# Strassen's seven products for half of the K tiles of 20 feed-forward input groups

## The diff under test

In groups 1 to 10 of both feed-forward inputs the K tiles are taken in fours. The first two of each four form a 2 by 2 by 2 block problem (two K tiles, two token tiles, gate and up columns), done with seven products (Strassen, in Winograd's form) in place of eight; the other two are multiplied as before. The four sums of x blocks (s) are made once per feed-forward; the four sums of weight blocks (t) are made by VectorE for every four units, rounded by ScalarE and their low parts made by VectorE. GpSimd makes all low parts of the weight units of these groups. The first product of a group lies in one accumulator bank, three others in the other banks of PSUM's second half, and VectorE puts the eight banks together (`combine`, `combine_banks`); both halves of PSUM are in use in every group. The hidden activations are transposed into SBUF and split into high and low parts only in the output stage. Core of the diff, new functions whole:

```diff
+    KH = KD // 2
+    PAIRS = KH // 2
+    PAIRED = {f"ffn{f}_in{g}": (f - 1) * (FG - 1) + g - 1 for f in (1, 2) for g in range(1, FG)}
+    K_ORDER = [k for i in range(PAIRS) for k in (i, KH + i, PAIRS + i, KH + PAIRS + i)]
+    S1, S2, S3, S4 = range(4)
+    T1, T2, T3, T4 = range(4)
 
...
-    pool_units = [*range(UNIT0["ffn1_in0"] + 7, UNIT0["ffn1_in0"] + 15, 2), *range(UNIT0["mix_out0"] + 5, done("mix_out0"), 2),
+    pool_units = [*(UNIT0["ffn1_in0"] + k for k in (7, 9, 11, 12, 13, 14, 15)),
+                  *range(UNIT0["ffn1_in1"], UNIT0["ffn1_out0"] + 6), *range(UNIT0["mix_out0"] + 5, done("mix_out0"), 2),
                   *range(UNIT0["mix_out1"] + 1, done("mix_out1"), 2), *range(UNIT0["q0"] + 5, UNIT0["q0"] + 13, 2),
-                  *(UNIT0[name] + k for name in ("k1", "v0") for k in (5, 7, 8, 10, 12, 14))]
+                  *(UNIT0[name] + k for name in ("k1", "v0") for k in (5, 7, 8, 10, 12, 14)),
+                  *range(UNIT0["ffn2_in0"] + 12, UNIT0["ffn2_out0"] + 6)]
...
+    hidT = put("hidT", [P, KF, SEQ], F32, at=big)
+    hidT_lo = put("hidT_lo", [P, KF, SEQ], F32R, at=big)
+    hidT_hi = put("hidT_hi", [P, KF, SEQ], F32R, at=big + KF * KB)
+    x_sum = put("x_sum", [P, 2, PAIRS, SEQ], F32, at=big + (KF - 8) * KB)
+    t_sum = put("t_sum", [P, 2, 4, BLK], F32, at=big + KF * KB)
+    t_lo = put("t_lo", [P, 2, 4, BLK], F32R, at=big + KF * KB)
+    t_hi = put("t_hi", [P, 2, 4, BLK], F32R, at=big + (KF + 16) * KB)
+    s_sum = put("s_sum", [P, 4, PAIRS, P], F32, at=big + (KF + 32) * KB)
+    s_lo = put("s_lo", [P, 4, PAIRS, P], F32R, at=big + (KF + 32) * KB)
...
+        UNIT = [(name, K_ORDER[k] if name in PAIRED else k) for name, n in groups for k in range(n)]
+
+        def pair_unit(n):
+
+            g = n // PAIRS
+            return UNIT0[f"ffn{1 + g // (FG - 1)}_in{1 + g % (FG - 1)}"] + 4 * (n % PAIRS)
 
...
+            def low_paired(f):
+
+                for g in range(1, FG):
+                    name = f"ffn{f}_in{g}"
+                    for i in range(PAIRS):
+                        u = UNIT0[name] + 4 * i
+                        pool.wait_ge(t_summed, PAIRED[name] * PAIRS + i + 1)
+                        low(u, BLK)
+                        low_units((u + 1, u + 2, u + 3))
+
...
-            def hi_units(unit0, k0, k1):
+            def hi_units(unit0, k0, k1, width=GW):
 
                 for k in range(k0, k1):
                     u = unit0 + k
                     act.wait_ge(raw_loaded[u % RAW], 16 * (u // RAW + 1))
                     if u >= RING:
                         act.wait_ge(unit_used, u - RING + 1)
-                    nc.scalar.activation(w_hi[:, u % RING, :], raw[:, u % RAW, :], ACT.Copy).then_inc(hi_ready, 1)
+                    nc.scalar.activation(w_hi[:, u % RING, 0:width], raw[:, u % RAW, 0:width],
+                                         ACT.Copy).then_inc(hi_ready, 1)
...
+            def t_high(n):
+
+                act.wait_ge(t_summed, n + 1)
+                nc.scalar.activation(t_hi[:, n % 2, :, :], t_sum[:, n % 2, :, :], ACT.Copy).then_inc(t_rounded, 1)
+
+            def s_high(f):
+
+                act.wait_ge(s_summed, f)
+                nc.scalar.activation(s_hi[:, :, :, :], s_sum[:, :, :, :], ACT.Copy).then_inc(s_rounded, 1)
+
+            def copy_first(f, g):
+
+                name = f"ffn{f}_in{g}"
+                act.wait_ge(unit_used, done(name) - 2)
+                act.wait_ge(staged, STAGED[f"ffn{f}_in{g - 1}"] + TOK)
+                nc.scalar.activation(scratch[:, 0:BLK], bank(1, 0, BLK), ACT.Copy).then_inc(first_copied, 1)
+
+            def silu_sum(f, g, t):
+
+                act.wait_ge(combined, 8 * PAIRED[f"ffn{f}_in{g}"] + 5 + 2 * t)
+                half = scratch[:, t * BLK:(t + 1) * BLK]
+                nc.scalar.activation(half, half, ACT.Silu, scale=rstd[:, t:t + 1]).then_inc(silu_ready, 1)
+
+            def hid_high(f, n):
+
+                act.wait_ge(hid_turned, (f - 1) * FG + n // 2 + 1)
+                nc.scalar.activation(hidT_hi[:, 2 * n:2 * n + 2, :], hidT[:, 2 * n:2 * n + 2, :],
+                                     ACT.Copy).then_inc(hid_rounded, 1)
+
             def ffn_in(f, norm):
-                u0 = UNIT0[f"ffn{f}_in0"]
                 act.wait_ge(rstd_ready, NORM[norm] + 1)
-                for i in range(FG // 2):
-                    for j in range(2):
-                        unit0 = i * (2 * KD) + (u0 + (1 + j) * KD)
-                        hi_units(unit0, 0, 4)
-                        silu(j, unit0)
-                        hi_units(unit0, 4, 11)
-                        hi_plain(hidT_hi, i * 8 + 4 * j, j, 2, turned, i * 4 + (TURN[f"ffn{f}_in0"] + 2 * j))
-                        hi_units(unit0, 11, KD)
+                for g in range(1, FG):
+                    u0 = UNIT0[f"ffn{f}_in{g}"]
+                    for i in range(PAIRS):
+                        u = u0 + 4 * i
+                        hi_units(u, 0, 1, BLK)
+                        if i == 0 and g > 1:
+                            copy_first(f, g - 1)
+                        hi_units(u, 1, 2)
+                        t_high(PAIRED[f"ffn{f}_in{g}"] * PAIRS + i)
+                        hi_units(u, 2, 3)
+                        if i == 0 and g == 1:
+                            silu(0, u0)
+                        elif i == 0:
+                            silu_sum(f, g - 1, 0)
+                        hi_units(u, 3, 4)
+                        if i == 0 and g > 1:
+                            silu_sum(f, g - 1, 1)
 
             def ffn_out(f):
-                last = f"ffn{f}_in{FG - 1}"
                 u0 = UNIT0[f"ffn{f}_out0"]
-                hi_units(u0, 0, 4)
-                silu(SET[last], u0)
-                hi_units(u0, 4, 11)
-                hi_plain(hidT_hi, 4 * (FG - 1), SET[last], 2, turned, TURN[last])
-                hi_units(u0, 11, KF)
+                hi_units(u0, 0, 1)
+                copy_first(f, FG - 1)
+                hid_high(f, 0)
+                hi_units(u0, 1, 2)
+                hid_high(f, 1)
+                hi_units(u0, 2, 3)
+                silu_sum(f, FG - 1, 0)
+                hid_high(f, 2)
+                hi_units(u0, 3, 4)
+                silu_sum(f, FG - 1, 1)
+                for n in range(3, KF // 2):
+                    hid_high(f, n)
+                    hi_units(u0, n + 1, n + 2)
+                hi_units(u0, KF // 2 + 1, KF)
 
...
+            def t_add(n):
+
+                a = pair_unit(n)
+                b = a + 1
+                dve.wait_ge(raw_loaded[a % RAW], 16 * (a // RAW + 1))
+                dve.wait_ge(raw_loaded[b % RAW], 16 * (b // RAW + 1))
+                if n >= 2:
+                    dve.wait_ge(unit_used, pair_unit(n - 2) + 2)
+                b11, b12 = raw[:, a % RAW, 0:BLK], raw[:, a % RAW, BLK:GW]
+                b21, b22 = raw[:, b % RAW, 0:BLK], raw[:, b % RAW, BLK:GW]
+                t1, t2, t3, t4 = (t_sum[:, n % 2, j, :] for j in (T1, T2, T3, T4))
+                nc.vector.tensor_tensor(t3, b12, b22, ALU.add)
+                chain(nc.vector.tensor_tensor(t1, b11, b12, ALU.add))
+                chain(nc.vector.tensor_tensor(t2, t1, b22, ALU.add))
+                nc.vector.tensor_tensor(t4, t2, b21, ALU.add).then_inc(t_summed, 1)
+
+            def t_low(n):
+
+                dve.wait_ge(t_rounded, n + 1)
+                nc.vector.tensor_tensor(t_lo[:, n % 2, :, :], t_sum[:, n % 2, :, :], t_hi[:, n % 2, :, :].bitcast(F32),
+                                        ALU.subtract).then_inc(t_split, 1)
+
+            def s_add(first, second):
+
+                for half, last in ((0, first), (1, second)):
+                    dve.wait_ge(taken, last)
+                    ks = slice(half * KH, half * KH + PAIRS)
+                    chain(nc.vector.tensor_tensor(x_sum[:, half, :, :], xT_hi[:, ks, :].bitcast(F32),
+                                                  xT_lo[:, ks, :].bitcast(F32), ALU.add))
+                a11, a21 = x_sum[:, 0, :, 0:P], x_sum[:, 0, :, P:SEQ]
+                a12, a22 = x_sum[:, 1, :, 0:P], x_sum[:, 1, :, P:SEQ]
+                s1, s2, s3, s4 = (s_sum[:, j, :, :] for j in (S1, S2, S3, S4))
+                nc.vector.tensor_tensor(s3, a21, a11, ALU.subtract)
+                chain(nc.vector.tensor_tensor(s1, a21, a22, ALU.subtract))
+                chain(nc.vector.tensor_tensor(s2, a11, s1, ALU.subtract))
+                nc.vector.tensor_tensor(s4, a12, s2, ALU.subtract).then_inc(s_summed, 1)
+
+            def s_low(f):
+
+                dve.wait_ge(s_rounded, f)
+                nc.vector.tensor_tensor(s_lo[:, :, :, :], s_sum[:, :, :, :], s_hi[:, :, :, :].bitcast(F32),
+                                        ALU.subtract).then_inc(s_split, 1)
+
+            gate0, up0 = scratch[:, 0:BLK], stage[:, 0, 0:BLK]
+            gate1, up1 = scratch[:, BLK:GW], stage[:, 1, 0:BLK]
+            shared = stage[:, 1, BLK:GW]
+
+            def combine(f, g):
+
+                n = PAIRED[f"ffn{f}_in{g}"]
```

(291 more changed lines are left out.)

13 lines of the change are left out of this document (6 added, 7 removed).

## The program it belongs to

```python
# x (1, 256, 2048); D_FF = 5632; one layer, all float32
def _swiglu(x, w_in, w_out):
    gate, up = jnp.split(x @ w_in, 2, axis=-1)      # w_in (2048, 11264)
    return (jax.nn.silu(gate) * up) @ w_out         # w_out (5632, 2048)

def reference(...):
    h = x
    h = h + 0.5 * _swiglu(_rmsnorm(h, g_ffn1), w_ffn1_in, w_ffn1_out)
    z = _rmsnorm(h, g_mix) @ w_mix_in               # then conv and gMLP groups
    ...
    h = h + jnp.concatenate([y_conv, y_gm], axis=-1) @ w_mix_out
    h = h + _cross_attention(_rmsnorm(h, g_xattn), _rmsnorm(mem, g_mem), w_xq, w_xk, w_xv, w_xo)
    h = h + 0.5 * _swiglu(_rmsnorm(h, g_ffn2), w_ffn2_in, w_ffn2_out)
    return _rmsnorm(h, g_final)
```

## The kernel as it stood

| what | value |
|---|---|
| timed, median of 3 | 2136.42 us |
| span of the profiled execution | 2134.1 us, 23529 instructions |
| PE busy | 2123.1 us (99%) |
| DVE busy | 1459.8 us (68%) |
| ACT busy | 964.6 us (45%) |
| POOL busy | 89.9 us (4%) |
| DMA | 412.65 MB, mean 193 GB/s |
| chain that ended last | PE 99% |
| granted TensorE clock | 9 tenths or more in all 40 slices |

### Profiler output for the unedited kernel

The page is one execution under the profiler, slowest core; times in us unless marked ns, Lnnn a source line. Parts: engine busy times, 40 slices in busy tenths (PEclk is TensorE's granted clock), DMA queues, the critical chain, the costliest instruction groups (busy, mean ns, idle before and its releaser), DMA issues.

```text
span 2134.1 us, 23529 instructions
## 1 busy us (share of the span) xinstructions
PE 2123.1 (99%) x9477; PEld 1762.4 (83%) x9477; DVE 1459.8 (68%) x1755; ACT 964.6 (45%) x1090; POOL 89.9 (4%) x42
## 2 busy tenths in 40 slices
PE   9999999999999999999999999999999999999998
PEld 7888888888888888888888888888888888888887
DVE  6776667666474677898888884687776667664544
ACT  6444444444344444444554444445444444443433
POOL 2000000000000000004300220000000000000000
PEclk9999999999999999999999999999999999999999
DMA  7666666665556666755556554566666666655564
GB/s 257 208 195 191 195 192 194 196 193 192 195 189 196 186 201 204 221 183 192 191 190 198 166 177 159 188 206 199 196 192 193 195 190 196 193 194 194 193 193 147
DMA packets 160401, 412.65 MB, mean 193 GB/s; under 512 B 12716, under 2 KB 14628, under 8 KB 160164
## 3 DMA queue, kind: packets, MB, share of 16 engines
q1 hardware_dynamic: 81728, 210.00, 31.7%
q10 hardware_dynamic: 78564, 201.15, 31.0%
HBM read 409.01 MB, written 2.10 MB: 193 GB/s over the span
## 4 chain that ended last, share of the span: by engine, by line
PE 99%; ACT 0%; DMA 0%; DVE 0%; SPq 0%; issue 0%; ACTq 0%; DVEq 0%
PE ps L1196 97%; PE ps L1223 1%; DMA raw<-in_w_ffn_in 0%; PE ps L1364 0%; DVE h L1125 0%; ACT scratch L657 0%; PE ps L1210 0%; SPq L310 0%; DVE ms_part L1140 0%; ACT w_hi L379 0%; DVE xT_lo L710 0%; ACT xT_hi L390 0%; ACT h L679 0%; SPq L295 0%; ACT h L681 0%
## 5 line engine op out<-in xcount | busy, mean ns | idle before, releaser
L702 DVE TENSOR_TENSOR w_lo<-raw,w_hi 128x1024 fp32r<-128x1024 f32 x734 | 908.4, 1246 | 564.9 <-ACT w_hi L379 558.1
L379 ACT ACTIVATE w_hi<-raw 128x1024 fp32r<-128x1024 f32 x767 | 806.0, 1061 | 979.9 <-PE ps L1196 908.5
L1196 PE MATMUL ps<-w_hi,xT_hi 128*128 128x512 f32 x1848 | 494.5, 389 | 0.1
L1196 PE MATMUL ps<-w_hi,xT_lo 128*128 128x512 f32 x1848 | 493.9, 389 | 0.0
L1196 PE MATMUL ps<-w_lo,xT_hi 128*128 128x512 f32 x1848 | 493.9, 389 | 0.0
L1196 PEld LDWEIGHTS ps<-w_hi,xT_lo 128*128 128x128 f32 x1848 | 347.0, 188 | 72.1
L1196 PEld LDWEIGHTS ps<-w_lo,xT_hi 128*128 128x128 f32 x1848 | 347.0, 188 | 71.9
L1196 PEld LDWEIGHTS ps<-w_hi,xT_hi 128*128 128x128 f32 x1848 | 346.7, 188 | 72.2 <-DVE xT_lo L710 0.5
L762 DVE STREAM_TRANSPOSE ps<-stage 32x256 f32<-32x256 f32 (+1 forms) x464 | 241.5, 520 | 8.6
L1196 PE MATMUL ps<-w_hi,hidT_hi 128*128 128x512 f32 x700 | 188.5, 389 | 0.0
L1196 PE MATMUL ps<-w_hi,hidT_lo 128*128 128x512 f32 x700 | 188.5, 389 | 0.0
(11 more groups left out here) (144 smaller groups left out, 909.6 us busy)
## 6 DMA issues: line engine op xcount, KB each, us to landing
raw<-in_w_ffn_in SPq DMA_DIRECT2D x178, 512.0 KB, 4.7
raw<-in_w_ffn_in ACTq DMA_DIRECT2D x173, 512.0 KB, 4.6
raw<-in_w_ffn_out SPq DMA_DIRECT2D x88, 512.0 KB, 4.5
raw<-in_w_ffn_out ACTq DMA_DIRECT2D x88, 512.0 KB, 4.5
raw<-in_w_mix_in SPq DMA_DIRECT2D x40, 512.0 KB, 4.0
raw<-in_w_mix_in ACTq DMA_DIRECT2D x40, 512.0 KB, 4.1
raw<-in_w_mix_out SPq DMA_DIRECT2D x16, 512.0 KB, 4.6
raw<-in_w_mix_out ACTq DMA_DIRECT2D x16, 512.0 KB, 4.5
```

Source lines behind the costliest of these rows:

```text
L379: nc.scalar.activation(w_hi[:, u % RING, :], raw[:, u % RAW, :], ACT.Copy).then_inc(hi_ready, 1)
L702: nc.vector.tensor_tensor(w_lo[:, u % RAW, :], raw[:, u % RAW, :], w_hi[:, u % RING, :].bitcast(F32), ALU.subtract).then_inc(lo_ready, 1)
L1196: ins = nc.tensor.matmul(bank(s, t * GW + b * BLK, BLK), xs[:, k, t * P:(t + 1) * P], ws_[:, (unit0 + k) % (RING if ws_ is w_hi else RAW), ...
```

## Timing with the edit

Run time went up by 10.3%.

The changed kernel takes 2357.14 us (median of 4 runs, 2356.36 to 2357.84) against 2136.36 us beside it: a ratio of 1.1033, 95% interval 1.1017 to 1.1049. That is 221 us slower, where 14 us were forecast.

The account below looks back on a forecast made before the run. TensorE was taken to bound the kernel; 54 us fewer matmuls would be lost to a new loop and waits, 20 groups adding 8 us and feed-forward starts about 3 each, 14 in all: 2150 us, range 2103 to 2192.

Parts of the forecast that it names:

- Fewer matmuls, 54 us saved: TensorE in the fours: 45 matmuls run for 48, 10.2 us per four units, removing 54 us over 80 fours.
- the durations in the sum: Per four: VectorE's four weight sums 2.4 us, their low parts 2.28, GpSimd's low parts 8.9 after the sums.
- the forecast put 43.9: Time per changed group: 43.9 us against 43.5, so 20 groups add 8 us.
- the forecast had up to 2: Group end: the last eight products want both low parts at once and wait up to 2 us for GpSimd.
- The loop that the forecast named: Per four: load issue, landing, sums, rounding, one more unit, next load; 10.1 us, or 10.9 when loads start in pairs.
- its leaning to slower (0.58): Whole kernel: chance 0.58 of slower by over 0.2%, against 0.36 for faster by over 0.2%.
- the ends of the groups and the start of each feed-forward: Group ends: sums' low parts 2 to 3 us later than TensorE wants; each feed-forward's start adds about 3 us.

## Afterwards

### Why the prediction was wrong

The kernel became 221 us slower (2136.4 to 2357.1), where 14 us were forecast, and the main cause is one that the forecast did not have: VectorE's instructions with two SBUF inputs and GpSimd's subtractions, which read SBUF too, hold each other up. When GpSimd's subtractions in these groups were replaced by memsets of the same total length (0.53 + 0.96 + 0.96 us a unit), which read nothing (the low parts are then left out, and all waits stay), the kernel took 2163.1 us. So 194 of the 221 us go with the reading. The Trainium skill, page "SBUF — State Buffer", section "Who interferes with whom", states it: a VectorE instruction with two SBUF inputs contends with a GpSimd instruction that reads SBUF, and not with one that only writes. The runs agree on both halves: a first sum took up to 2.88 us with the subtractions (1.98 on average), 0.69 with memsets.

- Fewer matmuls, 54 us saved: right. TensorE ran 9237 matmuls in place of 9477, and most of the saving showed once the hold-up was gone and the loads were better placed: with single memsets for GpSimd's subtractions (low parts left out) and all loads issued by SyncE the kernel took 2106.5 us, 30 under the kernel before.
- The step that failed: the durations in the sum. The forecast gave VectorE 2.4 us for the four weight sums and 2.28 for their low parts, and GpSimd 8.9 us for four units, from rows in which the two engines seldom worked at once; it had no term for what they do to each other. Together the two first sums took 1.98 and 1.80 us on average where 0.69 is the undisturbed time, the low parts 3.79, and GpSimd 10.6 per four. Summed, VectorE was held for (1.98 + 1.80 - 2 x 0.69) x 80 + (3.79 - 2.29) x 80 = 312 us in these lines and 34 us more in the gate products, and GpSimd for 80 x (10.6 - 8.5) = 168 us (undisturbed, its four instructions take 3 x 2.41 + 1.27 = 8.5).
- Why this lay on the path: VectorE's sums, ScalarE's rounding of them and VectorE's low parts form a chain that each four must pass, and the low parts of one four stand in VectorE's queue ahead of the sums of the next. Undisturbed it is 2.8 + 1.9 + 2.3 = 7.0 us and hides behind TensorE's 10.2. Held up it was 7.1 + 1.9 + 3.9 = 12.9 us in the changed kernel's trace from 407.75 to 420.66 us, and 12.9 is the median distance of all fours too, and that became the pace: TensorE took 53.4 us per group where the forecast put 43.9. Besides, TensorE waited 62 us for GpSimd's low parts, once in each group and up to 3.2 us, where the forecast had up to 2. Where nobody waits for VectorE the same hold-up is cheap: 320 spare two-input additions beside GpSimd's subtractions, on the kernel before, cost 21 us in all.
- Moving the low parts to GpSimd was not wrong by itself: done alone, without the seven products, it left the time at 2136.6 us (ratio 1.0002), since VectorE then has hardly an instruction with two SBUF inputs in these groups. It was wrong together with sums that read SBUF twice. Given back to VectorE, they cost nearly as much as the hold-up (2334.5 us, one run), so the change has no gain by that way either.
- The clock: TensorE's waits brought stretches at 1.2 GHz, in which matmuls followed each other every 0.43 us in place of 0.23. The mean granted clock was 0.973 of full speed, against 0.992 with the long memsets. Between them the lower level cost at most 0.027 x 2356 - 0.008 x 2159 = 46 of the 194 us. In the trace it came at 408 us behind a wait of 1.89 us, and it went when the waits went, so it is taken here as a result of them; no run changed the clock alone.
- The loop that the forecast named (second paired unit loaded behind a rounding, landing, sums, rounding, next load) exists, but was not what set the time. Only with the hold-up out of the way did it show: with GpSimd's subtractions replaced by single memsets the sums waited 122 us for loads, ScalarE's loads took 5.2 us to landing, and the kernel 2156.9 us. With all loads issued by SyncE the waits fell to 46 us and the time by 50. The forecast of 2150 us was thus nearly the time of the kernel without the hold-up, and its leaning to slower (0.58) holds there too; but of the 221 us measured, the largest term, 194, was left out. That it named the right side says nothing for it on that term.
- What is left of those 2106.5 us over the 2136.4 - 54.4 = 2082 that the matmuls allow, 24 us, the forecast had put down to the ends of the groups and the start of each feed-forward, and the trace of that run bears it out: from the first to the second four of a group TensorE took 11.1 us in place of 10.2 (20 times, 17 us in all), and two waits of 3.4 and 2.1 us came beside these. Why the 0.9 us is more than the wait of 0.5 us seen there stays open.

The hint was in the trace of before. GpSimd's 34 subtractions ran from 2.40 to 3.48 us and VectorE's low parts from 1.19 (median 1.23) to 3.42, and the timeline shows one of 1.89 us that began during the second of two GpSimd subtractions, which took 5.75 together where two alone take 4.8:

```profile
30.64 5.75 POOL L356 TENSOR_TENSOR w_lo<-raw,w_hi 128x1024 fp32r<-128x1024 f32 x2 [1.61 <-ACT w_hi L379]
...
35.58 1.89 DVE L702 TENSOR_TENSOR w_lo<-raw,w_hi 128x1024 fp32r<-128x1024 f32 x1
```

A mean over instructions that seldom meet hid both.

### What to carry to other kernels

Before work goes to GpSimd, count the VectorE instructions beside it that take both inputs from SBUF; price them at their own length plus up to a whole GpSimd instruction (here 0.69 us became 2.9 beside subtractions of 2.4), and ask whether anything waits for them. Durations from a profile in which two engines seldom overlap are not the durations of a kernel in which they always do: look at the longest one, not at the mean. And when a loop is found that could set the pace, write down every other chain through the same queue, with disturbed durations: the longest sets the pace, and the next one shows only when it is gone.

### What the runs showed of the hardware

The hold-up is not symmetric. An addition of 512 columns (0.69 us alone) took 2.77 us in the median beside back-to-back subtractions of 2.41, but made GpSimd only 0.41 us longer. In the changed kernel it is the same: in the four from 405.86 to 416.68 us, six times 512 columns with two SBUF inputs (two sums, and low parts of 2048 columns) ran beside GpSimd, and its four instructions took 10.8 us against 3 x 2.41 + 1.27 = 8.5, 0.4 us for each 512 columns. VectorE instructions with one input from PSUM stayed at 0.69 us beside the subtractions, and VectorE's transposes from SBUF to SBUF at 0.44.
